# An encoder layer's opening: value slabs asked for earlier, cosine copies given to GpSimd

## The edit

GpSimd's list begins with the memset of ones of the first value buffer, as before. Then it waits for x tile 0 (before: two more memset groups and x tile 2) and asks for the first value slab. It waits until VectorE's two copies of the norm weight are done, goes on with memsets, and asks for the second slab after x tile 3 (before: x tile 4). The eight copies of the cosine and sine tables from 32 to 64 and from 64 to 128 partitions move from VectorE, where two stood in each of the iterations 13 to 16, to GpSimd, all in iteration 10: the first four ahead of the issue of the first q and k slabs, the other four behind it.

```diff
+            cs_copies = []
+
             def wait_x(i):
                 tk._waits("pool", tk._deps((("xr", i % 6),), ()))
 
             vones(0)
+            wait_x(0)
+            issue_v(0)
+            tk._waits("pool", tk._deps(("g0",), ()))
             vones(1)
             kzero(0)
-            wait_x(2)
-            issue_v(0)
+            wait_x(3)
+            issue_v(1)
             kzero(1)
-            wait_x(4)
-            issue_v(1)
             kzero(2)
             kzero(3)
+            for q_ in range(4):
+                for n_ in (32, 64):
+                    src = arena[0:n_, O_CS + q_ * 1024:O_CS + (q_ + 1) * 1024]
+                    dst = arena[n_:2 * n_, O_CS + q_ * 1024:O_CS + (q_ + 1) * 1024]
+                    cs_copies.append((q_, dst, src))
...
             for t in range(NT + 5):
                 p1_iter(t)
                 clock[0] += 2.0
-                if 13 <= t < 17:
-                    q_ = t - 13
-                    for n_ in (32, 64):
-                        c_ = arena[:, O_CS + q_ * 1024:O_CS + (q_ + 1) * 1024]
-                        VCOPY(c_[n_:2 * n_, :], c_[0:n_, :], reads=(("cs", q_),), writes=(("cs", q_),))
                 run(9.0, lambda: pro(t))
                 if t == 10:
-                    wait_x(10)
-                    issue_qk(0)
+                    for q_, dst, src in cs_copies:
+                        if q_ == 2 and dst is cs_copies[4][1]:
+                            wait_x(10)
+                            issue_qk(0)
+                        tk.op("pool", lambda e, o_=dst, i_=src: e.tensor_copy(out=o_, in_=i_), (("cs", q_),), (("cs", q_), "pms"))
                 if t == 14:
                     wait_x(14)
                     issue_qk(1)
```

## The program it belongs to

```python
h = rms_norm(x, norm_mix_pre[l])                 # x: (B, 2048, 1024)
proj = h @ w_in[l]
u_pool, q, k, v, g_pool, g_attn = jnp.split(proj, split_pts, axis=-1)
y_pool = pool_mixer(u_pool, w_pool_grp[l], pool_scale[l]) @ w_pool_br[l]
q = apply_rope(q.reshape(B, S, N_HEADS, HEAD_DIM), cos, sin)
k = apply_rope(k.reshape(B, S, N_HEADS, HEAD_DIM), cos, sin)
...   # dilated window attention, merge of the groups, y_attn
mix = (jax.nn.sigmoid(g_pool) * y_pool + jax.nn.sigmoid(g_attn) * y_attn) @ w_out[l]
x = x + rms_norm(mix, norm_mix_post[l])
...   # SwiGLU block
```

## Where the time went without the edit

| what | before |
| --- | --- |
| time, median of 3 runs (range) | 1142.12 us (1141.06 to 1142.20) |
| profiled execution: time, span of its slowest core | 1141.81 us, 1140.3 us |
| TensorE busy, whole span | 1084.1 us (95%) |
| TensorE busy, 0 to 23 us | 4.05 us |
| TensorE busy, 23 to 42.7 us | 17.55 of 19.70 us, DMA engines 0.95 busy |
| TensorE busy, 100 to 1140 us | 1009.55 us |
| TensorE's mean granted clock over the span (share of full speed) | 0.996 |

### Its profile

How to read it: one execution, slowest core, us unless ns; L and a number is a source line. 1 busy time by engine, 2 the same in 40 slices (tenths; PEclk the granted TensorE clock), 3 DMA queues, 4 the chain that set the end, 5 groups by cost and what they waited for, 6 DMA issues and landing times.

```text
span 1140.3 us, 19712 instructions; the slowest of 8 cores (1137.2 to 1140.3 us)
## 1 busy us (share of the span) xinstructions
PE 1084.1 (95%) x6896; PEld 589.7 (52%) x6896; DVE 531.3 (47%) x827; ACT 471.3 (41%) x892; POOL 87.5 (8%) x173
## 2 busy tenths in 40 slices
PE   3799999999999999999999999999999999999995
PEld 2757564557665695444444444444444444444442
DVE  4844658765567765434346777211121112222221
ACT  4534477667566567222225878211111111211111
POOL 6220000000000000002000000211111000000000
PEclk9999999999999999999999999999999999999998
DMA  9941211120132304716004641654445210333321
GB/s 237 208 70 28 37 20 20 25 39 14 20 56 27 50 3 72 133 19 94 1 1 163 225 148 57 94 80 76 75 76 81 38 19 1 111 111 111 111 93 56
DMA packets 31920, 82.67 MB, mean 73 GB/s; under 512 B 4016, under 2 KB 4272, under 8 KB 31696
## 3 DMA queue, kind: packets, MB, share of 16 engines
q0 software_dynamic: 18768, 36.31, 20.9%
q1 hardware_dynamic: 13056, 45.10, 12.3%
HBM read 100.93 MB, written 16.78 MB: 103 GB/s over the span
## 4 chain that ended last, share of the span: by engine, by line
PE 79%; ACT 7%; DVE 6%; issue 4%; DMA 3%; ACTq 0%; DVEq 0%; SPq 0%; POOL 0%; POOLq 0%
PE ps L173 67%; PE ps L170 12%; ACT arena L184 6%; DMA arena<-x 3%; DVE arena L187 2%; DVE arena L190 2%; DVE arena L201 1%; ACT arena L255 1%; DVE ps L187 0%; DVE arena L197 0%; ACTq L68 0%; DVEq L68 0%; ACT L255 0%; SPq L210 0%; ACT arena L600 0%
## 5 line engine op out<-in xcount | busy, mean ns | idle before, releaser
L173 PE MATMUL ps<-arena 128*128 128x512 bf16 (+2 forms) x4304 | 926.1, 368 | 8.3 <-ACT arena L184 6.8
L173 PEld LDWEIGHTS ps<-arena 128*128 128x128 bf16 x4304 | 412.9, 98 | 471.9 <-issue 16.4
L184 ACT ACTIVATE arena<-ps 128x512 bf16<-128x512 f32 (+5 forms) x578 | 353.0, 619 | 618.0 <-PE ps L173 505.0
L187 DVE TENSOR_TENSOR arena<-ps,arena 128x512 bf16<-128x512 f32 (+3 forms) x332 | 223.9, 677 | 429.3 <-PE ps L173 325.8
L170 PE MATMUL ps<-arena 128*128 128x256 bf16 (+5 forms) x2336 | 222.0, 238 | 13.9 <-DMA arena<-w_v 5.8
L170 PEld LDWEIGHTS ps<-arena 128*128 128x128 bf16 x2336 | 167.3, 105 | 36.9 <-issue 20.6
L187 DVE TENSOR_TENSOR arena<-arena 128x512 bf16<-128x512 bf16 (+2 forms) x208 | 108.4, 524 | 70.2 <-ACT arena L184 61.2
L184 ACT ACTIVATE arena<-arena 128x1 f32<-128x1 f32 (+4 forms) x155 | 84.5, 551 | 28.9 <-DMA arena<-x 8.8
L187 DVE TENSOR_TENSOR ps<-ps,arena 128x512 f32<-128x512 f32 x96 | 67.2, 700 | 10.0
L190 DVE SCALAR_TENSOR_TENSOR arena<-arena 128x1024 bf16<-128x1024 f32 (+2 forms) x49 | 61.6, 1258 | 10.9 <-ACT arena L184 7.2
L176 PE MATMUL ps<-arena 128*128 128x128 bf16 x256 | 20.9, 230 | 20.7 <-DVE arena L190 19.9
(11 more groups left out here) (25 smaller groups left out, 85.2 us busy)
## 6 DMA issues: line engine op xcount, KB each, us to landing
arena<-x SPq DMA_DIRECT2D x32, 512.0 KB, 6.4
y<-arena SPq DMA_DIRECT2D x31, 512.0 KB, 3.1
arena<-y SPq DMA_DIRECT2D x16, 512.0 KB, 4.9
arena<-w_qk POOLq DMA_DIRECT2D x24, 256.0 KB, 4.1
arena<-w_fg POOLq DMA_DIRECT2D x22, 256.0 KB, 4.1
arena<-w_fu POOLq DMA_DIRECT2D x22, 256.0 KB, 6.2
arena<-w_fd POOLq DMA_DIRECT2D x11, 512.0 KB, 8.2
arena<-w_gt POOLq DMA_DIRECT2D x16, 256.0 KB, 4.1
```

What stands on the lines that cost most here:

```text
L173: tk.op("pe", lambda e: e.matmul(out, lhsT=lhsT, rhs=rhs, start=start, stop=stop), reads, writes, mark)
L184: tk.op("act", lambda e: e.activation(out=out, in_=in_, func=func, **kw), reads, writes)
L187: tk.op(eng, lambda e: e.tensor_tensor(out=out, in0=in0, in1=in1, op=op), reads, writes)
```

## Measured

About level: a run takes 0.40% less time than it did.

The changed kernel takes 1137.39 us (median of 6 runs, 1136.90 to 1137.41) against 1141.59 us for the kernel before (6 runs, 1141.06 to 1142.20): 4.2 us less, a ratio of 0.9960 with a 95% interval of 0.9950 to 0.9969. The prediction was 1139.2 us, faster. Executions in a slower state, in which cores of one die or both show a lower granted clock, are left out of every median here.

The account below looks back on a forecast made before the run. VectorE was taken to set the pace from 42.7 to 57.7 us, TensorE's work bounding it without the table copies; only that stretch counted: 1142.1 - 2.9 = 1139.2 us, range 1136.8 to 1141.8.

Parts of the forecast that it names:

- The early value slab: Value steps before 42.7 us: the removed 5.78 us wait counts almost nothing, as TensorE then waits for x tiles 10 and 11.
- The copies of the norm weight: In the opening: two copies, 3.51 us beside memsets, run uncontended but gain nothing, since x lands later.
- VectorE set the pace: 42.7 to 57.7 us: VectorE busy 13.79 us; without about 6 us of table copies some 7.7, so TensorE's 11.23 bound.
- The size of 2.9 us: Whole gain counted, from the stretch 42.7 to 57.7 us once the table copies leave VectorE.
- the cap of 3.77 us: 42.7 to 57.7 us: TensorE busy 11.23 of 15.00 us, so at most 3.77 us of idle time can go.
- The limit by the last x tile: Last x tile's square starts at 46.52 us, so tile 14 can be transposed near 49.7 us; this limits the gain.
- The way to a slower kernel: GpSimd copies of 4 us each delay first q and k matmul from 57.7 to 61 us: 1145 us; slower 0.08.
- That the gain stays: Behind the first 58 us TensorE is busy almost throughout, so what the opening gives should stay.

## Looking back

### Why the prediction was right, and where its sum was off

The main cause is that the eight copies of the cosine and sine tables left VectorE's list. Before, they stood between the scaling and the copying of the last x tiles, and VectorE, busy 16.06 of 17.30 us there, held TensorE back. With the copies alone moved to GpSimd, and the value slabs and memsets left as they were, the kernel took 1137.44 us against 1141.58 us; with all of the change it took 1137.39 us against 1141.59 us. So the copies bring 4.1 of the 4.2 us, which is all of it within the uncertainty.

**The early value slab counted as nothing: right.** The prediction let the removed wait of 5.78 us count for almost nothing, since TensorE would then wait for x tiles. With the slabs and memsets changed alone the kernel took 1141.17 us, a ratio of 0.9996 (0.9986 to 1.0006), although TensorE's first value step started at 17.89 instead of 21.83 us in the mean of the eight cores. It reached tile 10 at 38.72 us against 38.64 us before: none of the lead was left. On the slowest cores the square of tile 10 waited for its load in both, 1.63 and 1.64 us. The wait for the slab was long but stood before a later wait that the loads of x set.

**The copies of the norm weight counted as nothing: right.** They shrank from 3.51 to 1.47 us for the two, and the first transposes started at 9.39 instead of 11.26 us in the mean of the cores, but those of tile 3 came at 16.81 instead of 16.36 us. The prediction's reason was that x lands later. The square of tile 3 did start later, at 13.37 instead of 12.79 us, and on the slowest core it waited 1.63 us for its load; no run shows apart that the earlier slab took that DMA time.

**VectorE set the pace, and what it does without the copies no longer does: right.** After the change TensorE ran from tile 10 at 40.19 us to the first q and k matmul at 53.13 us without idle time. A slip of the sum changes nothing: the first pair of copies began before 42.7 us, so they count for 5.4 and not 6 us after it, and VectorE would have been left with 8.4 us and not 7.7, still less than TensorE's work.

**The size of 2.9 us: too small, by 1.3 us.** The term that was mis-sized is TensorE's work between 42.7 us and the first q and k matmul, put at its busy time of 11.23 us, and with it the cap of 3.77 us on the idle time that could go: 4.4 us went between tile 10 and the first q and k matmul. The prediction does not show how it came from 3.77 to 2.9 us; adding up the durations of TensorE's rows there, 12.2 us, would give it. The same instructions took 10.5 us after the change (42.60 to 53.13 us). Matmuls overlap: a row of 18 matmuls lasts 2.13 us, yet the next row begins 1.97 us after it began, and a row of eight transposes lasts 0.61 us and gives way after 0.44. The sum of rows counts each overlap twice, and the busy time counts the tail of a group as work where a gap follows: the 142 matmul records from tile 10 on showed 13.53 us busy with gaps, and 12.90 us without. The difference is 0.63 us, and four gaps of this kind with a tail of 0.16 us each make as much. So more than the visible idle time could go.

**The limit by the last x tile: it moved, which was not foreseen.** The last x tile's arrival was to cap the gain, with the transposes of tile 14 near 49.7 us; they started at 48.96 us. The square of the last tile waited for no load any more. GpSimd's copies had delayed the first q and k slabs (38.00 and 46.82 us instead of 35.88 and 41.59): of the six kernels traced, the two with the late slabs show no wait of that square, the four with early ones 0.90 to 1.21 us. With the slabs asked for early again and the copies behind them, tile 14 came at 49.98 us, but the kernel took 1137.68 us: 0.3 us more, within the uncertainty. What the delay is worth beyond that stays open.

**The way to a slower kernel, copies on GpSimd so slow that the first q and k slabs come late: it did not come.** The first four GpSimd copies took 6.14 us, not 16, and the first slabs were asked for at 38.00 us instead of the feared 48; single copies took 1.03 to 1.86 us, inside the 1 to 2 us that the prediction expected.

**That the gain stays: right.** From the first q and k matmul to the end the slowest core took 1082.6 us before and 1082.2 us after.

It also matters that another engine took the copies. With the copies left on VectorE but moved behind the scaling of the last x tile, the kernel took 1140.28 us, 1.3 us less than before: the first q and k matmul came 3.9 us earlier, and then TensorE waited 1.50 and 0.50 us for products with the tables, which stood behind the copies.

### What to carry to other kernels

Look for an engine whose busy time fills a stretch in which the main engine has gaps, and move out of its list what another engine can do in time; a long wait that stands before a later wait on something else can be worth nothing, as the 5.78 us here. To bound what a stretch can shrink to, take the distance from start to start of pipelined matmuls where they run back to back, not the sum of their durations or the busy time. After such a move, check what stands behind the moved work in its new list: here weight loads, whose delay happened to be harmless.

### What the runs showed of the hardware that was not expected

GpSimd's copies and VectorE's scaling of a tile (two inputs from SBUF) hold each other up in turn. The scaling took 1.28 us alone and 1.45 to 2.00 us where it began while a GpSimd copy ran; the copies took 1.03 us where no scaling ran as they began, and 1.84 to 1.86 us where one did. Beside GpSimd's memsets the scaling stayed at 1.28 us. VectorE's copies of the norm weight did not: the two took 3.51 us beside memsets and 1.47 us without. GpSimd's copies by line (shortest, median and longest in ns), the single copy at 39.09 us, and the timeline of VectorE in the kernel after:

```profile
L657 POOL COPY arena<-arena x8: 1027/1842/1859, 31.9 to 45.0; 32x1024 f32<-32x1024 f32 x4, 64x1024 f32<-64x1024 f32 x4
```

```profile
39.09 1.84 POOL L657 COPY arena<-arena 32x1024 f32<-32x1024 f32 x1
```

```profile
33.17 2.00 DVE L190 SCALAR_TENSOR_TENSOR arena<-arena 128x1024 bf16<-128x1024 f32 x1 [1.19 <-ACT arena L184]
...
38.76 1.28 DVE L190 SCALAR_TENSOR_TENSOR arena<-arena 128x1024 bf16<-128x1024 f32 x1 [1.01 <-ACT arena L184]
...
40.56 1.46 DVE L190 SCALAR_TENSOR_TENSOR arena<-arena 128x1024 bf16<-128x1024 f32 x1
```

The scaling at 38.76 us began before the copy at 39.09 us, took its 1.28 us and ended at 40.04; the copy ended 0.89 us after that, at 40.93. The next scaling began at 40.56 us, while the copy ran, and ended 1.09 us after it, at 42.02. All five scalings that began beside a copy end 1.07 to 1.09 us after that copy, and all six long copies 0.89 to 0.90 us after the scaling beside them: each seems to wait until the other's instruction is over, and then does its own work. The Trainium skill, page "SBUF — State Buffer", section "Who interferes with whom", says that a VectorE instruction with two SBUF inputs contends with a GpSimd instruction that reads SBUF, and not with one that only writes it; the rows of the scaling agree. The same section of the Trainium skill calls the ports that the two engines share an exclusive lock, and the ends of the rows agree with that too. From tile 10 on TensorE waited for none of this: VectorE was busy 10.75 of the 12.90 us.

The earlier value steps also met a lower clock. TensorE stood idle for 3.12 us before the transposes of tile 6, and the granted clock was then 0.62 of full speed over 30.0 to 33.8 us, that is partly at the lower of its two levels, 1.2 and not 2.4 GHz. Four of the eight cores show it, with 0.83 over 24 to 34 us; before the change all eight show 1.00 there. The windows view and the timeline of the kernel after:

```profile
30.00:33.80 3.80, 3.80 (x28) 3.06 (x27) 2.61 (x4) 1.92 (x5) 1.77 (x2) 0.62 1.03 277
```

```profile
29.73 1.01 PE L176 MATMUL ps<-arena 128*128 128x128 bf16 x8 [3.12 <-DVE arena L190]
...
30.54 3.27 PE L170 MATMUL ps<-arena 128*128 128x256 bf16 x18
33.65 0.61 PE L176 MATMUL ps<-arena 128*128 128x128 bf16 x8
```

Eighteen value matmuls took 3.27 us there and 2.13 us in the steps after. That this cost time is not shown: the scaling of tile 10 ended at 40.04 us and its transposes began at 40.19 us, so VectorE would hardly have let TensorE begin them sooner.
